# A hybrid decoder block on eight cores: the second value tile in halves and multiplied in three passes, the first slice of x in quarters, the last down pair in quarters

### What does this kernel compute?

```python
h = rms_norm(x, norm_mix_g[l])
proj = jnp.einsum('bsd,de->bse', h, w_in[l])            # eight pieces of 1024 columns
u, v, q, f_logit, i_val, g_out, gate_a, gate_b = jnp.split(proj, split_pts, axis=-1)
...                                                     # gated MLP branch, recurrent branch
x = x + jnp.einsum('bsd,de->bse', merged, w_out[l])
h = rms_norm(x, norm_ffn_g[l])
gu = jnp.einsum('bsd,df->bsf', h, w_gate_up[l])
gate, up = jnp.split(gu, [D_FF], axis=-1)
x = x + jnp.einsum('bsf,fd->bsd', jax.nn.silu(gate) * up, w_down[l])
return rms_norm(x, norm_final_g)
```

### What was edited?

`X0_CUTS` gets a fourth part, so slice 0 of x comes and is split in quarters of 256 tokens. The first quarter's high half is made by VectorE (`first_high`), no longer by ScalarE. Weight tile 1 comes in two halves (`w1`), the first ahead of x's slice 3 and the second behind it, and each half is split by itself. Steps 2 to 6 of `V0` go three times over the chunks: high by high for all eight, low by high for all eight, then high by low. The last pair of `down` (`last_pair`) leaves `own_tile`: it goes into `ps_b`, first 256 columns and then the other 256, each with six matmuls of 128x256; VectorE adds the rest of the right half meanwhile (`add_ffn_right`) and then the two quarters. The squares' sum of the tail has three parts in place of two, and ScalarE scales its 384 columns twice, by the guess and by its correction.

```diff
-X0_CUTS = [0, 2 * P, 4 * P, T]
+X0_CUTS = [0, 2 * P, 4 * P, 6 * P, T]
-FIRST_SPLITS = [("w0", 0), ("x0", 0), ("x0", 1), ("x0", 2), ("w0", 1), ("x1", 0), ("x1", 1), ("x", 2), ("w", 1), ("x", 3), ("x", 4), ("w", 2),
+FIRST_SPLITS = [("w0", 0), ("x0", 0), ("x0", 1), ("x0", 2), ("x0", 3), ("w0", 1), ("x1", 0), ("x1", 1), ("x", 2), ("w1", 0), ("x", 3), ("w1", 1),
+                ("x", 4), ("w", 2),
...
+            def first_high():
+
+                dve.wait_ge(vec_loaded, 16)
+                dve.wait_ge(x0_loaded[0], 16)
+                nc.vector.tensor_scalar(part(h_hi[:, 0, :], 0), part(raw[RAW_PLACE["x", 0][0]], 0),
+                                        vecs[:, V_MIX, 0:1], None, ALU.mult).then_inc(x0_hi_ready, 1)
...
+                if half == 0 and k < KC - 1:
+
+                    for c, tok in chunks:
+                        nc.tensor.matmul(v_bank(c), h_hi[:, k, tok], hi[:, w], start=False, stop=False)
+                    pe.wait_ge(h_lo_ready, x_parts(k))
+                    for c, tok in chunks:
+                        nc.tensor.matmul(v_bank(c), h_lo[:, k, tok], hi[:, w], start=False, stop=False)
+                    if k > 3:
+                        wait_lo(t)
+                    else:
+                        pe.wait_ge(w1_lo_ready, k - 1)
+                    for c, tok in chunks:
+                        last = nc.tensor.matmul(v_bank(c), h_hi[:, k, tok], lo[:, w], start=False, stop=False)
...
+            def last_pair():
...
+                for i in range(2):
+                    out = halved(ps_b, i)[:, 0:H // 2]
+                    for n, (k, c, w, half) in enumerate(parts):
+                        a, b = stationary("down", k)
+                        cols = slice(c + i * (H // 2), c + (i + 1) * (H // 2))
+                        nc.tensor.matmul(out, a, hi[:, cols], start=(n == 0), stop=False)
+                        nc.tensor.matmul(out, b, hi[:, cols], start=False, stop=False)
+                    for n, (k, c, w, half) in enumerate(parts):
+                        cols = slice(c + i * (H // 2), c + (i + 1) * (H // 2))
+                        last = nc.tensor.matmul(out, stationary("down", k)[0], lo[:, cols], start=False, stop=(n == 1))
+                    last.then_inc(last_done, 1)
...
             first_half_sum()
-            add_ffn(1)
-            gain(1)
+            add_ffn_right()
+            add_last(0)
+            gain_last(0)
+            add_last(1)
+            third_quarter_sum()
+            gain_last(1)
             final_norm()
```

More of the change, by code:

```diff
@@ L207, in place @@
         assert free_at[s][0] < max(begin, 1), (load, s)
-        had[s] = had.get(s, 0) + (load not in (("x", 0), ("x", 1), ("w", 0)))
+        had[s] = had.get(s, 0) + (load not in (("x", 0), ("x", 1), ("w", 0), ("w", 1)))
         placed[load] = (s, before.get(s), had[s])
@@ L260 @@
 LEFT = 3 * P
+LAST_COLS = [slice(H + i * (H // 2), H + (i + 1) * (H // 2)) for i in range(2)]
 def build(nc, x_t, x_own, w_stream, vectors, rows, final_row, w_spatial, rms_row, out):
@@ L381, in build @@
         const_ready, pool_const, lb_exp, lb_step = sem("const_ready"), sem("pool_const"), sem("lb_exp"), sem("lb_step")
+        x0_hi_ready = sem("x0_hi_ready")
+        w1_loaded = [sem(f"w1_loaded{i}") for i in range(2)]
+        w1_hi_ready, w1_lo_ready = sem("w1_hi_ready"), sem("w1_lo_ready")
         h_hi_ready, h_lo_ready, sq_ready, ssq_step = (
@@ L845, in _ @@
             nc.scalar.activation(warm[:], ones[:, 0:1], ACT.Abs_reciprocal_sqrt)
-            for b in range(2):
+            for b, cols in enumerate([slice(0, H)] + LAST_COLS):
                 act.wait_ge(x2_ready, b + 1)
@@ L877, in split_w0, with split_w1 @@
                 nc.vector.tensor_tensor(lo, src, f32(hi), ALU.subtract).then_inc(w0_lo_ready, 1)
+            def split_w1(b):
+                hi, lo, src = (halved(a, b) for a in (w_hi[hi_slot(1)], w_lo(1), raw[raw_slot(1)]))
+                dve.wait_ge(w1_hi_ready, b + 1)
+                nc.vector.tensor_tensor(lo, src, f32(hi), ALU.subtract).then_inc(w1_lo_ready, 1)
+            def first_high():
[3 more added lines that the diff above has]
+                                        vecs[:, V_MIX, 0:1], None, ALU.mult).then_inc(x0_hi_ready, 1)
             def split_x0(b):
-                dve.wait_ge(h_hi_ready, b + 1)
+                if b:
+                    dve.wait_ge(h_hi_ready, b)
+                else:
+                    dve.wait_ge(x0_hi_ready, 1)
                 nc.vector.scalar_tensor_tensor(out=part(h_lo[:, 0, :], b), in0=part(raw[RAW_PLACE["x", 0][0]], b),
@@ L1201, in split_act, with add_ffn_left @@
                              act_lo_ready)
-            def add_ffn(b):
-                dve.wait_ge(tiles_done, done("down", FC - 1 if b else LEFT_DOWN))
-                nc.vector.tensor_tensor(halved(resid, b), halved(proj_of("down"), b), halved(resid, b), ALU.add
+            def add_ffn_left():
+                dve.wait_ge(tiles_done, done("down", LEFT_DOWN))
+                nc.vector.tensor_tensor(halved(resid, 0), halved(proj_of("down"), 0), halved(resid, 0), ALU.add
                                         ).then_inc(x2_ready, 1)
-            def gain(b):
-                dve.wait_ge(x2_ready, b + 1)
-                nc.vector.tensor_tensor(halved(gained, b), halved(resid, b), halved(final_g, b), ALU.mult
+                dve.wait_ge(x2_ready, 1)
+                nc.vector.tensor_tensor(halved(gained, 0), halved(resid, 0), halved(final_g, 0), ALU.mult
                                         ).then_inc(x2_gained, 1)
@@ L1244, in _ @@
                     split_x0(t)
+                    if t == 0:
+                        lower_bounds()
                 elif kind == "x1":
@@ L1418, in value_step @@
                 t = TILE[f"V{half}", k // 2]
-                if half or k > 1:
+                if half or k > 3:
                     wait_hi(t)
+                elif k > 1:
+                    pe.wait_ge(w1_hi_ready, k - 1)
                 else:
@@ L1580, in own_tile @@
                     last = nc.tensor.matmul(out[:, H * half:H * half + w], stationary(unit, k)[0], lo[:, c:c + w],
-                                            start=False, stop=(k == last_k))
+                                            start=False, stop=(k == last_k[half]))
                 last.then_inc(tiles_done, 1)
+            def last_pair():
+                t = TILE["down", FC - 1]
+                hi, lo = w_hi[hi_slot(t)], w_lo(t)
+                wait_hi(t)
+                wait_lo(t)
+                pe.wait_ge(act_lo_ready, 4)
+                parts = pieces("down", FC - 1)
+                for i in range(2):
[9 more added lines that the diff above has]
+                    last.then_inc(last_done, 1)
             def sum_squares():
```

119 lines of the change are left out of this document (85 added, 34 removed).

### Where does the old version spend its time?

How to read it: one execution, slowest core, us unless ns; L and a number is a source line. 1 busy time by engine, 2 the same in 40 slices (tenths; PEclk the granted TensorE clock), 3 DMA queues, 4 the chain that set the end, 5 groups by cost and what they waited for, 6 DMA issues and landing times.

```text
span 413.1 us, 5034 instructions; the slowest of 8 cores (410.8 to 413.1 us)
## 1 busy us (share of the span) xinstructions
PE 404.5 (98%) x1930; PEld 337.0 (82%) x1930; DVE 306.1 (74%) x335; ACT 244.2 (59%) x278; POOL 8.7 (2%) x24
## 2 busy tenths in 40 slices
PE   8899999999999999999999999999999999999993
PEld 8688888888888888888888888889878888888882
DVE  3697356776869937789797445474889999888893
ACT  4883233445467825785645235354778898777762
POOL 2000002100000001000000000001000000000000
PEclk9999999999999999999999999999999999999998
DMA  6991115565657528766674054589999999999931
GB/s 167 313 324 62 51 52 154 173 197 189 217 192 243 165 72 207 274 212 202 188 217 158 2 203 154 203 234 327 322 319 333 307 342 337 330 330 325 344 122 51
DMA packets 25287, 88.96 MB, mean 215 GB/s; under 512 B 2992, under 2 KB 3376, under 8 KB 25264
## 3 DMA queue, kind: packets, MB, share of 16 engines
q1 hardware_dynamic: 24048, 85.27, 63.4%
q0 software_dynamic: 928, 3.15, 3.1%
q10 hardware_dynamic: 288, 0.22, 0.2%
HBM read 88.10 MB, written 0.53 MB: 215 GB/s over the span
## 4 chain that ended last, share of the span: by engine, by line
PE 94%; DMA 2%; DVE 1%; ACT 1%; SPq 1%; issue 0%; DVEq 0%
PE proj L1575 15%; PE proj L1577 15%; PE proj L1580 15%; PE proj L1521 6%; PE proj L1523 6%; PE proj L1527 6%; PE proj L1440 3%; PE proj L1436 3%; PE ps_b L1625 3%; PE proj L1437 3%; DMA raw<-x_t 2%; PE ps_a L1437 2%; PE ps_b L1436 2%; PE ps_a L1436 2%; PE ps_a L1440 2%; PE ps_b L1437 2%
## 5 line engine op out<-in xcount | busy, mean ns | idle before, releaser
L573 ACT CAST w_hi<-raw 128x1024 fp32r<-128x1024 f32 x76 | 79.2, 1047 | 83.0 <-PE proj L1580 42.5
L871 DVE TENSOR_TENSOR w_lo<-raw,w_hi 128x1024 fp32r<-128x1024 f32 x76 | 92.1, 1221 | 40.1 <-ACT w_hi L573 39.7
L871 DVE TENSOR_TENSOR late_split<-late_raw,late_split 128x1024 fp32r<-128x1024 f32 x29 | 35.1, 1219 | 3.6 <-ACT late_split L573 3.6
L1521 PE MATMUL proj<-h_hi,w_hi 128*128 128x512 f32 x112 | 35.4, 397 | 0.0
L1523 PE MATMUL proj<-h_lo,w_hi 128*128 128x512 f32 x112 | 34.6, 390 | 0.0
L1527 PE MATMUL proj<-h_hi,w_lo 128*128 128x512 f32 x112 | 34.5, 389 | 0.0
L573 ACT CAST late_split<-late_raw 128x1024 fp32r<-128x1024 f32 x29 | 30.2, 1052 | 4.7 <-DMA late_raw<-w_stream 4.3
L1575 PE MATMUL proj<-w_hi,h_hi 128*128 128x512 f32 x96 | 30.0, 393 | 0.0
L1577 PE MATMUL proj<-w_hi,h_lo 128*128 128x512 f32 x96 | 29.6, 389 | 0.0
L1580 PE MATMUL proj<-w_lo,h_hi 128*128 128x512 f32 x96 | 29.6, 389 | 0.0
L871 DVE TENSOR_TENSOR late_split<-late_raw,w_hi 128x1024 fp32r<-128x1024 f32 x19 | 23.2, 1219 | 4.4 <-ACT w_hi L573 4.3
(11 more groups left out here) (332 smaller groups left out, 826.3 us busy)
## 6 DMA issues: line engine op xcount, KB each, us to landing
raw<-w_stream SPq DMA_DIRECT2D x97, 512.0 KB, 5.0
late_raw<-w_stream SPq DMA_DIRECT2D x48, 512.0 KB, 11.3
x_apart<-x_t SPq DMA_DIRECT2D x4, 512.0 KB, 13.0
at_qry<-w_stream SPq DMA_DIRECT2D x4, 512.0 KB, 11.5
at_fgt<-w_stream SPq DMA_DIRECT2D x4, 512.0 KB, 12.8
raw<-x_t SPq DMA_DIRECT2D x2, 512.0 KB, 10.0
raw<-x_t SPq DMA_DIRECT2D x3, 256.0 KB, 7.3
raw<-w_stream SPq DMA_DIRECT2D x2, 256.0 KB, 4.8
```

The costliest lines, as they stand in the source:

```text
L573: nc.scalar.copy(w_hi[h][:], raw[slot][:]).then_inc(w_hi_ready, 1)
L871: nc.vector.tensor_tensor(lo[:], src[:], f32(hi[:]), ALU.subtract).then_inc(w_lo_ready, 1)
L1521: nc.tensor.matmul(halved(out, b), hi, halved(h_hi[:, k, :], b), start=(k == 0), stop=False)
```

### How fast was the old version?

| what | value |
|---|---|
| median of 3 runs | 414.61 us (414.56 to 414.67) |
| the profiled execution's own time | 414.83 us |
| its span on the slowest core, core 6 | 413.1 us |
| spans of the eight cores | 410.8 to 413.1 us |
| PE busy on core 6 | 404.5 us (98%) |
| PEld, DVE, ACT busy | 337.0, 306.1, 244.2 us |

### What did the forecast say?

The prediction took the slowest core's part ahead of step 2 and the tail behind the last matmul as what counts. Terms -0.65 and -0.33 gave -0.98 us off the 414.61 median: 413.6 us, range 412.5 to 414.3.

### Faster or slower?

The edit hardly moved the run time (-0.29%).

The changed kernel's median is 413.36 us against 414.82 us of the kernel before on the same chip; the ratio is 0.9971, with a 95% interval of 0.9962 to 0.9980: 0.29% faster, -1.20 us (-0.83 to -1.58). The two medians lie 1.46 us apart and the two means 1.26, because four of the changed kernel's 21 executions took 415.4 to 415.8 us. The forecast was 413.6 us and -0.98 us. The profiled execution took 413.19 us, with spans of 410.1 to 411.5 us.

What follows compares the result with a forecast made beforehand.

Steps and rivals of the forecast that it cites:

- A core's span is the start of its step 2 plus a constant: Whole core: from step 2 of V0 on, all run the same gapless matmuls, 393.8 us from step 2's fourth product.
- Both waits of step 2 go: -0.65: Step 2 of V0: waits for tile 1's high and low halves vanish; slowest core's fourth product from 19.29 to 18.64.
- What is late next: Ahead of step 2: arrivals set step 1's end, core 5 latest, waiting for x's slice 1; its step 2 begins at 17.95.
- Quarters of slice 0: 0: First loads: the extra issue is hidden by queue backlog, and gains end at slice 1's arrival; 0, other bound 0.45 us.
- extra issue is paid: Rival on first loads: slice 1 arrives 0.45 us later on core 5, giving 414.1 us; chance 0.16.
- first_high: First matmul: the warm-up holds PE and w_lo0's split queues behind on VectorE, so the new first split brings 0.
- The tail: -0.33: Behind the last matmuls: smaller square and no root's product; SyncE's store 0.35 us earlier, ScalarE's about 0.32.
- short matmuls: Rival in the tail: 256-column matmuls keep 0.23 us spacing, tail 0.75 us longer, giving 414.7 us; chance 0.08.
- The sum: Whole kernel: -0.65 ahead of step 2 and -0.33 in the tail, -0.98 us, giving 413.6 us; likeliest case's chance 0.52.
- slower: Rival on first loads: 128 more packets at a fixed price delay slice 1 by 1.4 us, giving 415.0 us; chance 0.07.
- full gain: Rival ahead of step 2: slice 1 early on every core, so core 6's whole 1.74 us goes, 412.5 us; chance 0.17.

Runs made afterwards that it cites:

- e3: Kernel before with only x's slice 0 in quarters and its first high half on VectorE: ratio 1.0000 to the kernel before, mean core +0.45 us.
- e5: The changed kernel, unedited, once more on another chip: ratio 0.9967 to the kernel before, mean core -1.08 us.
- e2: Kernel before with only the new tail (last pair in quarters): ratio 0.9995 to the kernel before, mean core -0.30 us.
- e1: Kernel before with only the three passes and weight tile 1 in halves: ratio 0.9980 to the kernel before, mean core -0.54 us.
- e4: Changed kernel with slice 0 in thirds and its first high half on ScalarE: ratio 0.9971 to the kernel before, mean core -0.82 us.
- e7: Changed kernel with each quarter of x's slice 0 brought by two DMAs: ratio 0.9999 to the kernel before, mean core -0.06 us.
- e6: Changed kernel with the first quarter's high half made by ScalarE again: ratio 0.9966 to the kernel before, mean core -1.09 us.
- e8: Changed kernel with x's slice 1 in quarters too: ratio 0.9962 to the kernel before, 413.89 us, mean core -1.31 us.
- e9: Kernel before with only the three passes, weight tile 1 whole: ratio 0.9995 to the kernel before, mean core -0.38 us.
- e10: Kernel before with only weight tile 1 in halves, chunk by chunk: ratio 0.9982 to the kernel before, mean core -0.49 us.
- e11: Changed kernel with the last two quarters of slice 0 issued by ScalarE: ratio 1.0015 to the kernel before, mean core +0.07 us.
- e12: Changed kernel with slice 0's last two quarters issued by ScalarE and slice 1 in quarters: ratio 1.0019 to the kernel before, mean core +0.03 us.

### Why was the prediction right, and where it was not?

*A core's span is the start of its step 2 plus a constant.* Right: in the profiled execution span minus start of step 2 is 394.1 to 394.4 us on the eight cores, against 394.5 unwaited before; the forecast was 0.33 less, and the mean is 0.3 less. One wait comes in between: in the profiles of ten of the twelve experiments, though in none of the kernel before, the changed kernel, e3 and e5, the first matmul of the `down` tiles starts late on one to three cores, by 0.15 to 1.53 us. The trace names no releaser. The largest is on core 4 of e2, ScalarE, VectorE and PE:

```profile
375.60 1.05 ACT L587 CAST w_hi<-late_raw 128x1024 fp32r<-128x1024 f32 x1 [0.34 <-DMA late_raw<-w_stream]
376.56 0.67 ACT L730 ACTIVATE silu<-proj,inv_ffn 128x512 f32<-128x512 f32 x1
377.26 0.75 DVE L1234 SCALAR_TENSOR_TENSOR act<-proj,inv_ffn,silu 128x512 f32<-128x512 f32 x1
378.12 0.47 PE L1647 MATMUL proj<-late_split,act_hi 128*128 128x512 f32 x1 [1.53 <-issue]
```

The kernel has PE wait there for VectorE's product `act`, which still reads the PSUM banks that `down` then fills. In all 15 cases of 0.15 us or more PE starts 0.10 to 0.11 us after the end of that product. Here the product waits for `silu`, and `silu` stands on ScalarE behind the cast of a weight tile for which ScalarE had waited 0.34 us; where the rest of the 1.53 comes from isn't shown. This core was e2's slowest (414.9 us) and set that execution's time.

*Both waits of step 2 go: -0.65.* Right in mechanism, and in size within what can be measured: e1 has -0.83 us (-0.46 to -1.16) in the whole time and -0.54 on the mean core. In the profiled pair the slowest core's part ahead of step 2 fell by more, some 1.2 us. Not seen was that one of the two edits would have done.

*What is late next.* Half right. On core 4 of the changed kernel it is x's slice 1, as forecast. Without the quarters it can be a later part of slice 0: in e4 (core 7), and in e1, whose slowest core stood 1.26 us in step 0 for the second part. And with no wait at all a core's step 1 depends on how fast PE starts (last section), which the forecast didn't have.

*Quarters of slice 0: 0.* The argument failed; the number is not refuted. The argument was that an extra issue is lost in the queue's backlog and that the gain ends at slice 1's arrival. e7 shows no such backlog, since the DMA engines idle as soon as issues are short, and e3 shows a price of 0.45 us where the quarters stand without the new steps. With the new steps what they are worth lies between +0.04 and -0.56 (e5 against e4 on the mean core), and by the whole time it is nothing (e4). The traces lean to a gain but don't show one: on the mean core step 1 starts at 11.28 to 11.97 us in five kernels with quarters (the changed kernel 11.28 and, in e5, 11.97; e3, e6, e8) and at 11.68 to 12.06 in six with thirds (before, e1, e2, e4, e9, e10). That the profiled execution comes to 17.41 for its slowest step 2, where I had 17.95, is one draw of the arrivals: the same kernel in e5 has 19.57 on core 1 and 17.77 on the next. The *extra issue is paid* rival was right that an issue has a price; whether something comes back for it with the new steps is open. *first_high* at 0 was right (e6).

*The tail: -0.33.* Right to the hundredth in the trace: 4.59 became 4.26, 4.72 became 4.40. The matmuls of 256 columns start 0.119 us apart where I took 0.112 and the estimate by the Trainium skill (TensorE: Matmul & The Clock Gate, Part 3, The mechanism) gave 0.21, with which the trace disagrees; so the rival of *short matmuls* is out. In the whole time of e2 it isn't to be seen, as 0.08% can't be, but the mean core has it (-0.30).

*The sum.* -0.98 forecast; -1.20 (-0.83 to -1.58) and, on the second chip, -0.33% (-1.37, from -0.79 to -1.95) measured. On the mean core the steps and the tail add up: -0.54 and -0.30, and e4, which has both, -0.82. That the first interval holds -0.98 is in part luck, as the forecast took the latest arrival of one execution for that of all.

The *slower* rival (a price per packet) and *full gain* did not come. Slice 1 ahead of PE on every core, the condition of *full gain*, isn't enough for it: e8's profile has that, and e8 gains 1.58 us (0.96 to 2.20) against before, where 412.5 asks for 2.1. What is left there is PE's slow start on some cores (last section) and waits of 0.28 and 0.56 us for the first quarter on two.

### What carries over to other kernels?

An edit ahead of a wait can cost when it is made alone and be free, or pay, once the wait is gone: cost each edit against the kernel that has the others too. Where two edits remove the same wait, forecast them as one. When the slowest of eight cores sets the time, read all cores' spans: their mean was known to 0.12 to 0.25 us here, the time's own ratio to 0.35 to 1.1. But the time itself stays that of the slowest core: e9 gains 0.38 us on the mean core and nothing in its time.

### What was not expected of the hardware?

A PE that stands idle early can pay twice. PE of core 2 of e9, whose first loads came late:

```profile
1.07 3.85 PE L1760 MATMUL ps_a<-ones 128*128 128x128 f32 x20 [1.07 <-POOL decay L528]
7.29 1.12 PE L1534 MATMUL proj<-w_hi,h_hi 128*128 128x512 f32 x2 [2.36 <-ACT h_hi L600]
8.21 1.05 PE L1537 MATMUL proj<-w_lo,h_hi 128*128 128x512 f32 x2
9.06 1.05 PE L1540 MATMUL proj<-w_hi,h_lo 128*128 128x512 f32 x2
...
11.26 0.63 PE L1540 MATMUL ps_a<-w_hi,h_lo 128*128 128x512 f32 x2
11.72 0.62 PE L1534 MATMUL ps_b<-w_hi,h_hi 128*128 128x512 f32 x2
```

and its stretches of 1 us, with the granted clock third from last:

```profile
7.00:8.00 1.00, 0.71 (x2) 0.65 (x3) 1.00 (x3) 0.57 (x2) 0.00 (x0) 0.68 0.97 354
8.00:9.00 1.00, 1.00 (x3) 0.77 (x3) 0.09 (x1) 0.39 (x1) 0.00 (x0) 0.50 1.02 320
...
11.00:12.00 1.00, 1.00 (x6) 0.80 (x5) 1.00 (x2) 1.00 (x2) 0.00 (x0) 1.00 0.90 344
```

After 2.36 us without work the granted clock is 0.50 (1.2 GHz), and two matmuls take 0.85 us (8.21 to 9.06) in place of 0.46 (11.26 to 11.72); step 0 takes 7.18 us (7.29 to step 1's start at 14.47) and not the 5.5 of 24 matmuls at full spacing. This one core ended at 414.7 us and set the time. After like waits on other cores it went either way. On core 7 of e11 (2.0 us) and core 3 of e12 (2.8 us) the granted clock also read 0.50 behind the wait; on cores 5 and 0 of e11 (3.1 and 2.6 us) and core 4 of e6 (1.49 us) PE came back at full speed.

In e5, core 1 (413.6 us) lost as much behind a wait of 1.46 us, but differently:

```profile
1.07 4.64 PE L1830 MATMUL ps_a<-ones 128*128 128x128 f32 x20 [1.07 <-POOL decay L531]
...
8.16 1.06 PE L1587 MATMUL proj<-w_lo,h_hi 128*128 128x512 f32 x2
9.01 1.06 PE L1590 MATMUL proj<-w_hi,h_lo 128*128 128x512 f32 x2
```

Its warm-up took 4.64 us, where that of e9's core 2 had sped up and took 3.85. So here the clock hadn't fallen in the wait; it most likely hadn't risen before it. The spacing is the same 0.85 us for two, up to 10.45. The view of the clock reads 1.00 on this core until its first record at 10.12, so the spacing of starts is what counts. A core without a wait starts slowly too, as core 0 of the changed kernel:

```profile
5.35 1.20 PE L1584 MATMUL proj<-w_hi,h_hi 128*128 128x512 f32 x2
6.35 0.72 PE L1587 MATMUL proj<-w_lo,h_hi 128*128 128x512 f32 x2
```

Its first two products take 1.00 us in place of 0.46. So the price of a late first tile is its delay or some 1.5 to 1.7 us more (step 0 takes 6.96 on core 1 of e5 and 7.18 us on core 2 of e9, less 5.5), and which of the two can't be told from the wait alone. Four of 21 executions of the changed kernel in the first comparison had one core at 413.6 us or more; they weren't profiled, so that a late start of this kind lies behind them is only likely.
